# Which slots the merge's weight slabs take, in what order they are loaded, and when h is read back

**Trace summary.** How to read it: one execution, slowest core, us unless ns; L and a number is a source line. 1 busy time by engine, 2 the same in 40 slices (tenths; PEclk the granted TensorE clock), 3 DMA queues, 4 the chain that set the end, 5 groups by cost and what they waited for, 6 DMA issues and landing times.

```text
span 2458.8 us, 37492 instructions; the slowest of 8 cores (2436.4 to 2458.8 us)
## 1 busy us (share of the span) xinstructions
PE 2259.0 (92%) x13042; PEld 1117.1 (45%) x13042; DVE 1132.3 (46%) x1900; ACT 966.1 (39%) x1721; POOL 661.1 (27%) x635
## 2 busy tenths in 40 slices
PE   6999899998989999989999988888877998999996
PEld 2444344444434444434554445444443444455553
DVE  2221577777722412154221478888886322422134
ACT  3110578887311311153110467767752211311124
POOL 2001155544210000021000247777751100000003
PEclk9999899999999999999999989999988998999998
DMA  9756325254493664568645517776685843643422
GB/s 156 101 68 77 79 27 53 27 52 58 53 168 52 95 83 65 81 130 194 88 65 64 135 45 148 148 146 144 133 162 111 155 67 43 95 69 52 70 44 78
DMA packets 246694, 226.39 MB, mean 92 GB/s; under 512 B 50832, under 2 KB 213104, under 8 KB 246384
## 3 DMA queue, kind: packets, MB, share of 16 engines
q0 software_dynamic: 207248, 139.78, 45.1%
q1 hardware_dynamic: 39264, 84.22, 11.1%
HBM read 323.58 MB, written 40.15 MB: 148 GB/s over the span
## 4 chain that ended last, share of the span: by engine, by line
PE 76%; DVE 8%; ACT 6%; issue 5%; DMA 4%; POOL 1%; SPq 1%; DVEq 0%; ACTq 0%; POOLq 0%
PE bank L363 75%; DMA sb_arena<-w_in 1%; ACT sb_arena L955 1%; ACT sb_arena L927 1%; DVE sb_xn L1205 1%; DMA sb_arena<-xT 1%; DVE sb_arena L1389 1%; DVE sb_arena L1205 1%; ACT sb_arena L792 1%; ACT sb_arena L889 1%; DMA sb_arena<-pool 1%; POOL sb_arena L1719 1%; DVE sb_arena L1403 0%; DVE sb_arena L1367 0%; DVE sb_arena L1281 0%
## 5 line engine op out<-in xcount | busy, mean ns | idle before, releaser
L363 PE MATMUL bank<-sb_xn,sb_wsl 128*128 128x512 bf16 (+1 forms) x4912 | 969.9, 354 | 45.8 <-DVE sb_arena L1403 25.2
L363 PEld LDWEIGHTS bank<-sb_xn,sb_wsl 128*128 128x128 bf16 x4912 | 446.9, 99 | 524.6 <-issue 89.6
L363 PE MATMUL bank<-sb_arena 128*128 128x128 bf16 (+4 forms) x3272 | 500.7, 301 | 34.7 <-DVE sb_arena L1599 7.0
L363 PE MATMUL bank<-sb_arena,sb_wsl 128*128 128x512 bf16 (+1 forms) x2256 | 442.2, 351 | 16.5 <-DMA sb_wsl<-w_o 11.1
L363 PEld LDWEIGHTS bank<-sb_arena 128*128 128x128 bf16 (+1 forms) x3272 | 258.3, 99 | 250.5 <-issue 64.4
L1215 DVE TENSOR_TENSOR sb_arena<-bank,sb_arena 128x512 bf16<-128x512 f32 (+1 forms) x220 | 134.2, 611 | 478.4 <-PE bank L363 475.9
L813 ACT ACTIVATE sb_arena<-bank 128x512 f32<-128x512 f32 (+1 forms) x220 | 116.9, 533 | 504.4 <-PE bank L363 472.7
L363 PEld LDWEIGHTS bank<-sb_arena,sb_wsl 128*128 128x128 bf16 x2256 | 205.6, 99 | 234.2 <-issue 24.3
L363 PE MATMUL bank<-sb_xn,sb_arena 128*128 128x512 bf16 (+1 forms) x1488 | 294.2, 351 | 13.4 <-DMA sb_arena<-w_in 11.7
L792 ACT ACTIVATE sb_arena<-sb_arena 128x512 bf16<-128x512 f32 (+1 forms) x200 | 100.4, 556 | 301.3 <-DVE sb_arena L1227 220.5
L363 PEld LDWEIGHTS bank<-sb_xn,sb_arena 128*128 128x128 bf16 x1488 | 134.7, 99 | 158.9 <-issue 23.2
(11 more groups left out here) (154 smaller groups left out, 1988.8 us busy)
## 6 DMA issues: line engine op xcount, KB each, us to landing
sb_wsl<-w_gu POOLq DMA_DIRECT2D x25, 1024.0 KB, 17.0
sb_wsl<-w_in POOLq DMA_DIRECT2D x40, 512.0 KB, 14.0
sb_arena<-ssm SPq DMA_DIRECT2D x32, 512.0 KB, 8.0
o_ssm_s<-sb_arena SPq DMA_DIRECT2D x32, 512.0 KB, 6.5
sb_arena<-w_gu POOLq DMA_DIRECT2D x13, 1024.0 KB, 17.0
sb_wsl<-w_d POOLq DMA_DIRECT2D x9, 1024.0 KB, 15.1
sb_wsl<-w_in POOLq DMA_DIRECT2D x32, 256.0 KB, 13.7
hscr<-sb_arena SPq DMA_DIRECT2D x4, 2048.0 KB, 11.6
```

The costliest lines, as they stand in the source:

```text
L363: return e.matmul(out, l, r, start=start, stop=stop)
```

**Starting point.**

- time, median of 3 runs: 2460.98 us (2457.14 to 2461.94)
- span of the profiled execution, slowest core (5): 2458.8 us
- spans of the 8 cores: 2436.4 to 2458.8 us
- PE busy on core 5: 2259.0 us (92%)
- DVE, ACT, POOL busy on core 5: 1132.3, 966.1, 661.1 us

**Task.**

```python
proj = u @ w_in
z, xbc, dt_raw, v, gates = jnp.split(proj, cuts, axis=-1)
...
a_branch = y @ w_ssd_out
pooled, new_pool = _pool(v, pool0, pos0)
pooled = jnp.einsum('blgc,gcd->blgd', pooled.reshape(b, l, N_POOL_GROUPS, POOL_GC), w_pool_group)
b_branch = (pooled.reshape(b, l, POOL_DIM) * pool_scale) @ w_pool_out
g = jax.nn.sigmoid(gates.astype(jnp.float32)).reshape(b, l, N_BRANCH, D_MODEL).astype(x.dtype)
h = h + (g[:, :, 0] * a_branch + g[:, :, 1] * b_branch) @ w_o
h = h + 0.5 * _swiglu(_rmsnorm(h, norm_ffn2), w_ffn2_gu, w_ffn2_down)
```

**Patch.** The merge's slabs are listed for POOL in another order (`MERGE_LOADS`), three of them get other slots (gab 1 and gab 3 the slot of v 0, po 1 slot 5), po 0 is issued between two steps of the pooling on POOL, and SP's read of h waits for one more event, the first `a` matmuls of chunk 4. In sub-batch 1 the slot of po 0 is then no longer taken by po 1, so that o 0 follows po 0 itself. What is computed, the matmuls and the sizes of the transfers stay as they were.

```diff
+MERGE_LOADS = [('so', 0), ('gab', 0), ('po', 0), ('gab', 1), ('so', 1), ('so', 2), ('po', 1), ('gab', 2), ('so', 3), ('gab', 3)]
...
-    merge = {('so', 1): 4, ('gab', 1): 5, ('so', 2): ('so', 0), ('gab', 2): ('gab', 0), ('po', 1): 1, ('pg',): 6, ('so', 3): 4, ('gab', 3): 5,
+    merge = {('gab', 1): ('v', 0), ('so', 1): 4, ('so', 2): ('so', 0), ('po', 1): 5, ('gab', 2): ('gab', 0), ('pg',): 6, ('so', 3): 4, ('gab', 3): ('v', 0),
              ('o', 0): ('po', 0), ('o', 1): ('so', 0)}
...
-        if n >= 4 and w[0] in ('so', 'gab'):
+        if n >= 4 and w[0] in ('so', 'po'):
             pool.wait_ge(mm_done, ('pg', s, 1, len(SBS[s].ts) - 1))
...
         pool_tails(sb, 1)
         pool_save(sb, 2)
+        load(s, ('po', 0))
         pool_tails(sb, 0)
         pool_save(sb, 1)
         pool_save(sb, 0)
...
         sp.wait_ge(dve_done, ('merged', s, 1, len(sb.ts) - 1))
+        sp.wait_ge(mm_done, ('a', s, 4, 0))
         for t, (lo, n) in enumerate(sb.ts):
             e.dma_start(out=k.h[:, :, lo:lo + n], in_=k.hscr[:, :, lo:lo + n]).then_inc(k.h_in[t].up(('h', s, t)), 16)
```

More of the change, by code:

```diff
@@ L82, in weight_plan @@
     p['pg',] = [('w_pg', 0, 8, 0, 256, 0, 0)]
[L83 to L87, removed]
+    for what, q in MERGE_LOADS:
+        if what == 'so':
+            p['so', q] = [('w_so', 0, 8, q * 256, 256, 0, 0), ('w_so', 1024, 8, q * 256, 256, 0, 256)]
+        elif what == 'gab':
+            p['gab', q] = [('w_in', 0, 8, 7200 + q * 256, 256, 0, 0), ('w_in', 0, 8, 8224 + q * 256, 256, 0, 256)]
+        else:
+            p['po', q] = [('w_po', 0, 8, q * 512, 512, 0, 0)]
     for ct in range(2):
@@ L1877, in pool_program @@
         for w in PLAN:
-            if w[0] in ('so', 'gab', 'po', 'o') and w not in (('so', 0), ('gab', 0)):
+            if w[0] in ('so', 'gab', 'po', 'o') and w not in (('so', 0), ('gab', 0), ('po', 0)):
                 load(s, w)
```

**Forecast.** PE was taken as the bound, losing time to four late merge slabs and slow clock behind them. Core 5: 2458.8 - 36.2 = 2422.6; core 6: 2454.9 - 30.7 = 2424.2, slowest; 2.2 above gives 2426 us, range 2418 to 2438.

**After the run.** Run time went down by 1.5%.

The changed kernel takes 2426.0 us (2425.0 to 2426.2), the one before 2461.5 (2457.1 to 2462.7) beside it. The ratio is 0.985, with a 95% interval of 0.982 to 0.988; the prediction was 2426, with a range of 2418 to 2438.

The account below looks back on a forecast made before the run.

Parts of the forecast that it names:

- The four waits: Merge, PE waiting for gab 1 twice, po 1 and o 0: all go, 27.1 us idle on core 5, 25.8 on core 6.
- The clock comes back with the idle time: Slow matmuls behind the merge waits return to full clock: 9.1 us on core 5; core 6 1.6, 1.4, nothing and 1.9.
- Which core ends last: Whole span: core 6 becomes the slowest at 2424.2 us, core 5 ends at 2422.6.
- What is late next: Merge chunk 2: so 1, issued as before, lands about 677.5 and is wanted at 681.8, a margin of 4 us.
- Added costs of nothing: Pooling: po 0's earlier issue, 0.94 us at most, is hidden; its megabyte near pool0 costs 0 to 11.2, taken as 0.
- The sign of error that was named: Pooling of sub-batch 1: the prediction is wrong if PE's waits there grow because of po 0.
- h hidden: Merge from chunk 4: h, read later, has 64 us until out_proj asks for it and took at most 30.8.
- Rival A: Merge chunk 6: h collides with slabs, gab 3 comes 5 us late; 2434 in one sub-batch, 2442 in both; chance 0.17.
- B: Merge chunk 2: so 1 takes gab 1's place, landing 3.5 us late in each sub-batch; 2437; chance 0.05.
- C: Merge chunk 2: gab 1 is not issued earlier, as POOL reaches it only after pool_g; 16.9 us stay, 2443; chance 0.03.
- Rival D: Merge loops: dense matmuls on eight cores lower the granted clock; at 0.77 88 us more, 2514; chance 0.03.

Follow-up runs that it names:

- e3: Changed kernel with gab 1 listed behind so 1 again, its slot staying v 0's: 2439.7 and 2442.7 us, ratio 0.992 to the kernel before.
- e4: Changed kernel with o 0 of sub-batch 1 held until the last b matmuls of chunk 7: 2437.4, 2442.0 and 2443.4 us.
- e1: Kernel before with only po 1 moved, to v 0's slot in both sub-batches: 2438.7 and 2438.8 us, ratio 0.991.
- e5: Changed kernel with po 0 issued after the last pooling step again, right ahead of gab 1: 2423.2 us, one time only.
- e7: Changed kernel with pool0's first two loads ahead of the final-state stores and po 0's early issue undone: 2417.5, 2418.6, 2418.8 and 2421.7 us.
- e6: Changed kernel with SP's two final-state stores in sub-batch 1 behind pool0's first two loads: 2419.0 to 2419.8 us, the second time 2421.1 to 2422.8.
- e2: Changed kernel without the new wait ahead of reading h, read after chunk 1 as before: 2426.3 us, ratio 0.986.

**Why the prediction was right, and which of its steps missed.**

- *The four waits are removed.* Shown: none is left on any core. e3 brings back the two at gab 1 and e4 the one at o 0, at their old sizes, with a cost near their terms (15 against 16.9; 16 against 13.4). The wait at po 1 was taken away together with o 0's in e1 and not brought back by itself.
- *The clock comes back with the idle time.* Shown: granted clock 1.00 at the four places, 0.80 and 0.71 again in e3. The size taken for core 5, 9.1, was right there: PE's busy time in the merge, from chunk 2 to `out_proj` in sub-batch 0 and from chunk 2 to the end of `out_proj` in sub-batch 1, fell from 106.5 + 149.3 to 103.6 + 143.0, by 9.2 us. That it fell by only 3.2 over the span is due to other stages (next point). For core 6 the term was 4.9. Not every wait costs clock: behind the 2.16 us at po 1 on core 6 nothing is lost.
- *Which core ends last.* This step missed. The sum named core 6 as the slowest, at 2424.2; it was core 5, at 2424.6. Core 5 fell 34.2 instead of 36.2, core 6 35.8 instead of 30.7. The merge is not where the sum erred: its two stretches (from chunk 2 to `out_proj`, and to the end of `out_proj` in sub-batch 1) became 36.3 us shorter on core 5 (36.2 in the sum) and 31.2 on core 6 (30.7). The sum took the rest of the span to stay as it was, and it did not: PE came to chunk 2 of sub-batch 0 at 684.1 us on core 5, 4.0 later than before, and at 680.8 on core 6, 4.4 earlier. The change touches next to nothing ahead of that point. By 390 us, in the mixer, 2.4 of the 4.0 and 1.4 of the 4.4 had come about behind one wait of PE for ACT that has the same length in the four rows below. PE's timeline there, on core 5 before and after:

```profile
305.24 1.89 PE L363 MATMUL bank<-sb_xn,sb_wsl 128*128 128x512 bf16 x8 [3.19 <-ACT sb_arena L866]
...
306.34 3.57 PE L368 MATMUL bank<-sb_xn,sb_wsl 128*128 128x512 bf16 x8 [3.19 <-ACT sb_arena L871]
```

And on core 6 before and after:

```profile
307.23 3.57 PE L363 MATMUL bank<-sb_xn,sb_wsl 128*128 128x512 bf16 x8 [3.19 <-ACT sb_arena L866]
...
305.70 1.89 PE L368 MATMUL bank<-sb_xn,sb_wsl 128*128 128x512 bf16 x8 [3.19 <-ACT sb_arena L871]
```

On core 5 the granted clock over the 16 us from there was 1.00 before and 0.71 after. So the clock fell behind this wait in one execution and not in the other, and on the two cores the other way round. Single cores vary by even more: core 5 took 2424.6, 2421.7 and 2414.8 in three executions of the changed kernel, while the slowest of eight was 2424.6, 2424.5 and 2423.5. The two errors, 2 one way and 5 the other, left the maximum where the sum had put it, in part by luck; the mean of the cores would have given the more honest term.
- *What is late next: so 1 with a margin of 4 us.* Right, 4.7. This remains the tightest of the margins worked out here.
- *Added costs of nothing.* po 0's issue is covered by a 10.18 us wait for DVE. Its megabyte near pool0 costs at most a little (e5, e7). The sign of error that was named, longer waits of PE at the pooling of sub-batch 1, does not show in the mean: at the pooling's copies (line 1019 before, 1024 after) PE waits 7.7 us a core before and 8.0 after, up by 5.1 on core 1 and down by 2.6 on core 6. What those loads wait for was for the most part in SP's own queue (e6).
- *h hidden.* Right: it lands 17 to 33 us after an issue that is some 64 us ahead of need. e2 shows that its move neither costs nor brings time.
- *Rival A (h against chunk 6).* gab 3 lands 19.9 us after its issue at 717.6, so 738.4 with its second half, and chunk 6 begins at 753.2: 15 us to spare where the rival needed less than none. In sub-batch 1 it took 24.4 from 1972.6, with 2009.8 - 1972.6 - 0.9 - 24.4 = 12 to spare.
- *Rivals B and C.* so 1 was in time; gab 1 was issued at 655.0, with 0.24 us of waiting. C is what e3 builds, at the 15 us that it costs.
- *Rival D (the clock falls in a dense merge).* Out: 117.00 of 117.00 us busy at 1.00 on core 5, and a clock of 1.00 in the same stretch on all eight cores. The rule of the Trainium skill that stood beside it ("TensorE: Matmul & The Clock Gate", Part 1), 13/16 for a die with three cores at work, would have shown as 0.81 in that row, an estimate from that page; these executions don't agree with it.

**What to carry to other kernels.**

When a late weight slab stalls PE, count the idle time and then the slow matmuls behind it, a third again here in the mean; a wait of 3 us cost clock in one execution and none in another. Look for what stands ahead of the load in its queue before looking for a faster transfer: a buffer that is free does nothing if its load is issued behind another buffer's wait (e3), and a load that is issued in time is late if a megabyte of stores goes ahead of it (e6). Where eight cores run alike, forecast the group of slow cores and not one of them.

**What the runs showed of the hardware that was not expected.**

The clock's answer to a short wait is not the same each time (the wait of 3.19 us above). And of two neighbouring cores one waits longer. Total waits of PE for one slab, in us, by core:

| | 0 | 1 | 2 | 3 | 4 | 5 | 6 | 7 |
|---|---|---|---|---|---|---|---|---|
| gab 1, before | 7.4 | 11.8 | 5.7 | 12.2 | 7.5 | 11.7 | 11.7 | 2.0 |
| gab 1, e1 | 11.6 | 8.9 | 12.8 | 6.2 | 6.6 | 11.7 | 7.3 | 11.5 |
| gab 1, e3 | 12.9 | 5.4 | 11.6 | 3.5 | 6.5 | 12.0 | 13.0 | 8.7 |
| o 0, before | 9.1 | 11.6 | 9.4 | 11.3 | 9.5 | 11.1 | 11.9 | 8.9 |
| o 0, e4 | 9.6 | 11.4 | 9.0 | 11.5 | 9.1 | 11.3 | 9.6 | 11.8 |

In each of the twenty pairs (0 and 1, 2 and 3, 4 and 5, 6 and 7) one core waits 1.6 us or more longer than the other, and which of the two it is changes from run to run. So the waits removed were largest on four cores, one of each pair, and these set the time. The Trainium skill ("HBM Reference", Specifications (TRN2)) says that the two cores of such a pair share the bandwidth of one memory, with about 358 GB/s for each when both stream. The stretches behind the waits moved 148 to 247 GB/s, and core 5 moved 128 GB/s while it waited (678 to 686 us), under that share, so the pairs are shown but a lack of bandwidth as their cause is not; it wasn't tried apart.
